# Writing out TensorE's sixteen expert turns of a two-layer encoder trunk on Trainium2

## The chip, the cores and the metric

One core of a Trainium2 chip runs the whole kernel. The metric is the device time of one execution in microseconds (us). The core has five engines that run their own instruction streams and meet at semaphores: TensorE (PE, matrix products; PEld is its loading of stationary operands), VectorE (DVE), ScalarE (ACT), GpSimd (POOL) and SyncE (SP), which here issues most of the transfers. In front of every engine stands a sequencer, which reads the instructions, waits on semaphores, computes with registers and takes branches.

## The reference, cut to what matters

The input is 256 tokens of 1024 numbers; 16 learned tokens go in front, which makes 272. Layer 0 is a convolution module, layer 1 a differential attention. After each of them comes the same kind of mixture of experts, and a layer norm after every part:

```python
def expert_step(acc, p):
    w1e, w3e, w2e, c = p
    h = jax.nn.silu(x2d @ w1e) * (x2d @ w3e)
    return acc + c[:, None] * (h @ w2e), None
```

There are 16 experts, and `c` is zero for all but two experts of a token: the router picks one of four groups and in it the two best of four experts. An expert has three matrices of float32, `w1` and `w3` of 1024 x 512 and `w2` of 512 x 1024, 2 MB each.

## The kernel before, in words

**Items and turns.** The kernel doesn't multiply every token with every expert. For each expert it collects the tokens that chose it, in items of 32 tokens. The router stage writes into `tab`, an int32 table in SBUF, for each layer the 17 bounds of 16 turns: turn t works on the items from bound t up to bound t+1. Which expert a turn works on is written beside them. Experts without a token come last, so the last turns of a layer can be empty: their two bounds are equal. How many are empty is known only when the kernel runs.

**What TensorE does in a mixture** (`mixture` at L674). After some matmuls that only keep the engine active (`keep_warm`) it gathers the first item's tokens and turns them (L681, L682). Then it goes through the turns: `expert` (L684) is a test whether the turn has items (`pe.If(hi - lo)`, L685) and around the item a loop over the turn's items (`pe.Fori(lo, hi)`, L686). An item (L635) is 64 matmuls with `w1` and `w3` (L649), the gathering of the next item (L621), two turns of the hidden values (L657), two turns of the gathered tokens (L632), and 32 matmuls with `w2` (L670). The gathering is 24 matmuls in layer 0 and 16 in layer 1, so an item has 124 or 116 matmuls, each with a weight load as an instruction of its own. Before it uses a half of a matrix, it waits for its transfer (`arrived`, L280), L646 and L668.

**How the turns are written in the program.** The code of a turn stands in the program three times, in a loop of five rounds (L689). Each round loads four bounds from `tab` into registers (`first_items`, L274, reported at L276): one TENSOR_LOAD, and for each value a register operation and a check of its range. The sixteenth turn stands behind the loop with a load of two bounds (L693). The round's number `it` is a register, and a wait for a transfer is against a value computed from it.

**The transfers.** SP loads the matrices into a ring of nine places of 2 MB, three turns ahead, in halves of 1 MB, at most four under way (`expert` L328, `later` L375). It issues the matrices of turn t once TensorE is through with turn t-3 (semaphores `h_ready` and `y_ready`). For an empty turn nothing is loaded.

**The other engines** work item by item beside TensorE: ACT takes the silu (L924) and moves results out and stores them (L932), DVE multiplies (L1307) and makes the next selection. They loop over all items of a layer without regard to turns.

**Behind the turns** TensorE goes on to `combine` (L525): for two tiles of 128 tokens it adds the scaled residual (L532) and the two gathered expert results (L535). They are gathered by POOL (L456) after the last item is stored. DVE takes over from there with the norm (L1330 to L1356), which in layer 1 ends in the output.

Of the kernel before, what the change touches and what calls it, by code (L numbers as in the profile page):

```python
# [42 lines left out]
EXPERTS = GROUPS * PER_GROUP  # L43
# [84 lines left out]
def trunk(nc, a, out):  # L128
    with ExitStack() as ctx:
# [5 lines left out]
        def sem(name):  # L135
            if name not in sems:
                sems[name] = ctx.enter_context(nc.semaphore(name))
            return sems[name]
# [133 lines left out]
        START = [E0, E1]  # L272

        def first_items(engine, l, turn, n, smallest=0):  # L274

            _, values = nc.values_load_multi_w_load_instructions(  # L276
                tab[0:1, l, bass.ds(turn, n)], engines=[engine.engine], min_val=smallest, max_val=MAX_ITEMS)
            return values
# [187 lines left out]
        def _(pe):  # L466
# [43 lines left out]
            def keep_warm(bank, n):  # L510


                for _ in range(n):
                    pe.matmul(ps[:, bank, :], ident, const[:, 0:512], start=True, stop=True)  # L514
# [97 lines left out]
            def gather(l, g, first, tiles):  # L612


                if tiles[0] == 0:
                    pe.wait_ge(sem(f"pick_ready{l}"), g + 1)
                    if not first:
                        pe.wait_ge(sem(f"xg_moved{l}"), g)
                for j in tiles:
                    for q in range(QUARTERS):  # L620
                        last = pe.matmul(ps[SLOTS * q:SLOTS * (q + 1), 2, 0:256], pick[:, j, :],  # L621
                                         tok[:, j, q * 256:(q + 1) * 256], start=(j == 0), stop=(j == TILES[l] - 1),
                                         skip_group_check=True)
                if j == TILES[l] - 1:
                    last.then_inc(sem(f"xg_ready{l}"), 1)

            def turn_gathered(l, g, first):
                pe.wait_ge(sem(f"xg_moved{l}"), g + 1)
                if not first:
                    pe.wait_ge(sem(f"xT_ready{l}"), g)  # L630
                for m in range(2):
                    last = pe.transpose(ps[:, 3, m * P:(m + 1) * P], xg[:, m * P:(m + 1) * P], ident)  # L632
                last.then_inc(sem(f"xg_turned{l}"), 1)
# [40 lines left out]
            def mixture(l):  # L674

                pe.sem_inc(sem(f"h_ready{l}"), 1)
                pe.sem_inc(sem(f"y_ready{l}"), 1)
                pe.wait_ge(sem(f"tok_ready{l}"), 2 * TILES[l])
                keep_warm(2, 8)
                pe.wait_ge(sem("tab_ready"), l + 1)  # L680
                gather(l, 0, True, range(TILES[l]))  # L681
                turn_gathered(l, 0, True)  # L682

                def expert(b, lo, hi, it):  # L684
                    with pe.If(hi - lo):  # L685
                        with pe.Fori(lo, hi) as g:  # L686
                            item(l, g, b, it)

                with pe.Fori(0, 5) as it:  # L689
                    at = first_items(pe, l, it * 3, 4)  # L690
                    for k in range(3):
                        expert(START[l] + 3 * k, at[k], at[k + 1], it)
                expert(START[l] + 45, *first_items(pe, l, EXPERTS - 1, 2), 0)  # L693

            for i in range(DIAGS):
                k, c = i % TAPS, DVE_CHUNKS + i // TAPS
# [7 lines left out]
            project_and_norm(0, PW2, cv, lambda k: pe.wait_ge(sem("normed"), k + 1))  # L706
            post_norm_and_route(0)
            mixture(0)

            combine(0)  # L710
# [102 lines left out]
            project_and_norm(1, OB, oT, lambda k: None)  # L813
            post_norm_and_route(1)
            mixture(1)
            combine(1)

# [656 lines left out]
```

## Time and profile before

| | |
|---|---|
| median of 3 runs | 827.4 us (824.4 to 828.65) |
| the profiled execution | 827.53 us, of which the span from first to last instruction is 825.4 us |
| TensorE busy | 708.4 us (86%) |
| TensorE loading weights | 458.1 us (55%) |
| VectorE, ScalarE, GpSimd busy | 310.8, 217.9, 20.4 us |
| chain of work that ended last | PE 58%, DVE 19%, DMA 13%, ACT 4%, issue 4% |
| mean granted TensorE clock | 0.939 of full speed |

The layers' mixtures stand from about 190 to 400 us and from about 626 to 804 us of the span. "Idle before" in a row is the time for which the engine had nothing to do before that group, with what ended it in an arrow; "issue" says that no semaphore of another engine ended it, but the engine's own sequencer. Rows of the sequencer carry the engine's name with a q (PEldq). The profile counts packets of each DMA queue; queues of the kind "instruction" bring program code. Kinds of rows are explained at each group.

### The profile page before, as it was taken

To read this page: it belongs to the slowest core of one execution; us is meant where nothing else is said; L and a number is where in the kernel's file an instruction comes from. 1 tells how busy PE (TensorE), PEld (TensorE's weight loads), DVE (VectorE), ACT (ScalarE), POOL (GpSimd) and SP (SyncE) were. 2 spreads that over 40 slices of the span, in tenths; PEclk is the share of its full clock that TensorE was granted. 3 is DMA by queue.
4 is the path that set the end of the run, shared out by engine and by line. 5 is a ranking of instruction groups with operands and counts; after the bars stand their busy time and mean duration, and the time that the engine had idled before them with its cause. 6 is when DMAs were issued, how large, how long until landed. Compare 5 with 4: busy or idle time off the path is not lost.

```text
span 825.4 us, 17675 instructions
## 1 busy us (share of the span) xinstructions
PE 708.4 (86%) x6878; PEld 458.1 (55%) x6879; DVE 310.8 (38%) x931; ACT 217.9 (26%) x528; POOL 20.4 (2%) x38
## 2 busy tenths in 40 slices
PE   5999989988989989895669999959976999998853
PEld 4887857744555545552248557847842555555421
DVE  0499962272222222210254106871253222222115
ACT  1211742241222212210341014564040222222130
POOL 0000000000000000000200001100000000000010
PEclk9999989989999999997769999999997999999986
DMA  9997041602799699998399100020017977919712
GB/s 299 366 393 292 3 140 33 223 0 84 275 388 394 248 396 377 362 359 304 120 361 387 66 1 1 1 102 1 1 50 279 397 272 278 357 33 363 279 59 108
DMA packets 86891, 174.44 MB, mean 211 GB/s; under 512 B 7856, under 2 KB 22041, under 8 KB 86857
## 3 DMA queue, kind: packets, MB, share of 16 engines
q1 hardware_dynamic: 72912, 157.36, 51.8%
q10 hardware_dynamic: 11673, 8.11, 3.2%
q0 software_dynamic: 2272, 8.52, 2.8%
q8 instruction: 20, 0.33, 0.2%
q14 instruction: 14, 0.11, 0.0%
HBM read 162.97 MB, written 11.01 MB: 211 GB/s over the span
## 4 chain that ended last, share of the span: by engine, by line
PE 58%; DVE 19%; DMA 13%; ACT 4%; issue 4%; SPq 1%; ACTq 0%; POOL 0%; DVEq 0%; POOLq 0%
PE ps L649 16%; DMA ring<-in_moe_w 10%; DVE work L1106 9%; PE ps L670 8%; PE ps L576 4%; PE ps L548 4%; PE ps L559 3%; PE ps L729 3%; PE ps L748 3%; PE ps L621 3%; PE ps L487 2%; PE ps L632 2%; PE ps L521 2%; DMA ring<-in_conv_w_pw 1%; DVE work L1307 1%
## 5 line engine op out<-in xcount | busy, mean ns | idle before, releaser
L649 PE MATMUL ps<-ring,work 128*32 128x256 f32 x2816 | 173.1, 400 | 28.9 <-DMA ring<-in_moe_w 15.2
L649 PEld LDWEIGHTS ps<-ring,work 128*32 128x32 f32 x2816 | 103.4, 115 | 90.8 <-issue 42.9
L838 ACT ACTIVATE work<-ps 128x256 f32<-128x256 f32 (+3 forms) x154 | 52.2, 354 | 223.4 <-PE ps L670 95.1
L1307 DVE TENSOR_TENSOR work<-work,ps 64x256 f32<-64x256 f32 x44 | 18.7, 424 | 218.1 <-ACT work L924 218.1
L670 PE MATMUL ps<-ring,work 128*32 128x256 f32 x1408 | 89.8, 383 | 0.0
L1106 DVE SCALAR_TENSOR_TENSOR work<-work,wdw 128x272 f32<-128x272 f32 x180 | 75.0, 511 | 0.0
L621 PE MATMUL ps<-tok,work 128*32 128x256 f32 x928 | 65.4, 389 | 0.0
L487 PE MATMUL ps<-xT,ring 128*128 128x272 f32 x256 | 62.4, 407 | 2.4 <-DMA ring<-in_conv_w_pw 1.8
L487 PEld LDWEIGHTS ps<-xT,ring 128*128 128x128 f32 x256 | 50.4, 198 | 13.7 <-issue 1.9
L670 PEld LDWEIGHTS ps<-ring,work 128*32 128x32 f32 x1408 | 38.9, 109 | 33.0 <-DVE work L1309 10.2
L924 ACT ACTIVATE work<-ps 64x256 f32<-64x256 f32 x44 | 16.6, 376 | 130.6 <-PE ps L649 130.6
L621 PEld LDWEIGHTS ps<-tok,work 128*32 128x32 f32 x928 | 30.7, 112 | 17.3 <-issue 3.0
L1297 DVE COPY work<-ps 128x256 f32<-128x256 f32 x46 | 19.6, 425 | 46.4 <-PE ps L632 46.4
L576 PE MATMUL ps<-xT,ring 128*128 128x272 f32 x128 | 32.2, 418 | 2.7 <-ACT xT L974 2.7
L514 PE MATMUL ps<-const 128*128 128x512 f32 x64 | 33.1, 671 | 0.0
L924 ACT ACT_TABLE_LOAD x21 | 26.9, 1283 | 20.7 <-issue 20.7
L748 PE MATMUL ps<-xT,ring 128*128 128x256 f32 x128 | 30.3, 383 | 1.4 <-ACT work L838 1.1
L576 PEld LDWEIGHTS ps<-xT,ring 128*128 128x128 f32 x128 | 26.0, 204 | 8.6 <-ACT xT L974 2.8
L548 PE MATMUL ps<-work,ring 128*128 128x272 f32 (+1 forms) x128 | 29.0, 387 | 1.4 <-ACT work L1047 0.9
L702 PE MATMUL ps<-work,tok 128*128 128x272 f32 x124 | 28.7, 393 | 1.1 <-DVE work L1094 1.1
L559 PE MATMUL ps<-work,ring 128*128 128x272 f32 (+1 forms) x128 | 29.5, 386 | 0.0
L852 ACT ACTIVATE tok<-const,wdw 128x128 f32<-128x128 f32 x62 | 23.5, 398 | 17.5 <-DVE wdw L1087 13.6
(216 smaller groups left out, 724.2 us busy)
## 6 DMA issues: line engine op xcount, KB each, us to landing
ring<-in_moe_w SPq DMA_DIRECT2D x120, 1024.0 KB, 11.8
ring<-in_conv_w_pw SPq DMA_DIRECT2D x12, 1024.0 KB, 11.8
ybuf<-work ACTq DMA_DIRECT2D x44, 128.0 KB
ybuf<-const POOLq DMA_DIRECT2D x2, 2048.0 KB, 7.8
ring<-in_kv_w_k SPq DMA_DIRECT2D x4, 1024.0 KB, 8.5
ring<-in_kv_w_v SPq DMA_DIRECT2D x4, 1024.0 KB, 10.8
ring<-in_attn_w_q SPq DMA_DIRECT2D x4, 1024.0 KB, 10.8
ring<-in_attn_w_o SPq DMA_DIRECT2D x4, 1024.0 KB, 12.2
```

What stands on the lines that cost most here:

```text
L487: last = pe.matmul(ps[:, 2 * (c % 2) + s, 0:T0], w[:, k, s, (c % 2) * P:(c % 2 + 1) * P], xT[:, k, :], start=(k == 0), stop=(k == NC_ - 1))
L514: pe.matmul(ps[:, bank, :], ident, const[:, 0:512], start=True, stop=True)
L548: last = pe.matmul(ps[:, c, 0:T], w[:, k, c * P:(c + 1) * P], src[:, k, 0:T], start=(k == 0), stop=(k == NC_ - 1))
L559: last = pe.matmul(ps[:, m_bank(c), 0:T], w[:, k, (c - 4) * P:(c - 3) * P], src[:, k, 0:T], start=(k == 0), stop=(k == NC_ - 1))
L576: last = pe.matmul(ps[:, n % banks, 0:T], w[:, k, (c % 4) * P:(c % 4 + 1) * P], src[:, k, lo:lo + T], start=(k == 0), stop=(k == NC_ - 1))
L621: last = pe.matmul(ps[SLOTS * q:SLOTS * (q + 1), 2, 0:256], pick[:, j, :], tok[:, j, q * 256:(q + 1) * 256], start=(j == 0), stop=(j == TI ...
L649: last = pe.matmul(ps[SLOTS * q:SLOTS * (q + 1), 0, 0:256], xTg[:, k, :], w[:, k, (q % 2) * 256:(q % 2 + 1) * 256], start=(k == 0), stop=( ...
L670: last = pe.matmul(ps[SLOTS * q:SLOTS * (q + 1), 1, 0:256], hT[:, k, :], w2[:, k, q * 256:(q + 1) * 256], start=(k == 0), stop=(k == 3), s ...
L748: last = pe.matmul(ps[:, 1, 0:SEQ], w[:, k, (c % 4) * P:(c % 4 + 1) * P], xT[:, k, META:T0], start=(k == 0), stop=(k == NC_ - 1))
L838: return act.activation(dst, src, ACT.Copy)
L924: act.activation(hs[64:128, :], ps[0:64, 0, 0:256], ACT.Silu).then_inc(sem(f"silu_ready{l}"), 1)
L1106: ins = dve.scalar_tensor_tensor(cv[:, c, :], glu[:, c, k:k + T0], tap(k, c), cv[:, c, :], ALU.mult, ALU.add)
```

## The change

The loop over five rounds of three turns, and the sixteenth turn behind it, are replaced by sixteen turns written out one behind the other. All 17 bounds are loaded at once, ahead of the first turn. The number of the round in the waits becomes the constant 0, and the number of the ring's place (`START[l] + 3 * turn`) is a constant in every turn, so the waits are against constants. No other engine's code is touched, and the order of TensorE's matmuls is the same.

```diff
-                with pe.Fori(0, 5) as it:
-                    at = first_items(pe, l, it * 3, 4)
-                    for k in range(3):
-                        expert(START[l] + 3 * k, at[k], at[k + 1], it)
-                expert(START[l] + 45, *first_items(pe, l, EXPERTS - 1, 2), 0)
+                at = first_items(pe, l, 0, EXPERTS + 1)
+                for turn in range(EXPERTS):
+                    expert(START[l] + 3 * turn, at[turn], at[turn + 1], 0)
```

## Rows read from the trace of the kernel before

**Rows 1.** The page: the span.
```profile
span 825.4 us, 17675 instructions
```

**Rows 2.** Chain of work that ended last, around 314: start us, us, what.
```profile
310.76 3.50 PE ps L649 x64
...
314.99 12.00 DMA ring<-in_moe_w
```

**Rows 3.** Windows in layer 0's mixture: engines' busy time, PEclk, DMA share, GB/s.
```profile
222.00:228.00 6.00, 5.82 (x101) 2.98 (x93) 1.91 (x7) 1.15 (x3) 0.00 (x0) 1.00 0.58 192
228.00:281.00 53.00, 49.38 (x800) 28.95 (x796) 11.45 (x42) 12.04 (x23) 0.00 (x0) 0.97 0.93 352
281.00:286.00 5.00, 4.82 (x81) 2.42 (x77) 1.91 (x7) 1.11 (x3) 0.00 (x0) 1.00 0.71 237
286.00:389.00 103.00, 87.19 (x1384) 51.23 (x1380) 21.00 (x77) 19.01 (x38) 0.00 (x0) 0.95 1.01 367
```

**Rows 4.** Timeline of TensorE, both mixtures: start us, us, what [idle before, what ended it].
```profile
194.66 5.35 PE L649 MATMUL ps<-ring,work 128*32 128x256 f32 x64 [2.25 <-issue]
...
245.04 5.35 PE L649 MATMUL ps<-ring,work 128*32 128x256 f32 x64 [2.59 <-issue]
...
295.31 3.66 PE L649 MATMUL ps<-ring,work 128*32 128x256 f32 x64 [2.58 <-issue]
...
381.98 3.64 PE L649 MATMUL ps<-ring,work 128*32 128x256 f32 x32 [5.54 <-DMA ring<-in_moe_w]
...
637.67 3.64 PE L649 MATMUL ps<-ring,work 128*32 128x256 f32 x32 [3.63 <-DMA ring<-in_moe_w]
...
747.46 3.66 PE L649 MATMUL ps<-ring,work 128*32 128x256 f32 x64 [1.54 <-issue]
...
778.50 5.35 PE L649 MATMUL ps<-ring,work 128*32 128x256 f32 x64 [2.17 <-issue]
```

**Rows 5.** Line 276, loads of bounds (192:195, 628:631, 745:747): ns min/median/max, first to last start.
```profile
L276 PEldq FUSED_REGOPS  x4: 146/148/160, 192.8 to 193.7; - x4
...
L276 PEldq TENSOR_LOAD <-tab x1: 535/535/535, 192.2 to 192.2; - x1
...
L276 PEldq TENSOR_LOAD <-tab x1: 1002/1002/1002, 628.2 to 628.2; - x1
...
L276 PEldq TENSOR_LOAD <-tab x1: 336/336/336, 745.2 to 745.2; - x1
```

**Rows 6.** TensorE's branches: L685, a turn's test, three stretches; L689, the loop's end.
```profile
L685 PEldq COMPARE_BRANCH  x3: 208/208/3364, 395.7 to 397.9; - x3
...
L685 PEldq COMPARE_BRANCH  x9: 207/207/336, 793.5 to 803.6; - x9
...
L685 PEldq COMPARE_BRANCH  x3: 207/207/207, 797.0 to 797.8; - x3
...
L689 PEldq COMPARE_BRANCH  x5: 76/214/216, 241.7 to 396.5; - x5
```

**Rows 7.** Window 446.6:583.8 and its code queue q8; all queues in 232.5:398 (no q8).
```profile
446.60:583.80 137.20, 124.44 (x599) 89.46 (x598) 60.49 (x167) 48.64 (x186) 8.59 (x21) 0.99 0.12 47
...
q8 instruction: 5, 0.08, 0.2%
...
q1 hardware_dynamic: 22623, 54.07, 88.4%
q10 hardware_dynamic: 2508, 2.49, 4.3%
q14 instruction: 1, 0.01, 0.0%
```

**Rows 8.** Timeline of all engines behind layer 1's mixture.
```profile
804.10 2.05 PE L532 MATMUL ps<-tok,const 128*128 128x512 f32 x2 [9.47 <-issue]
...
806.44 0.75 DVE L1330 SCALAR_TENSOR_TENSOR work<-work,small 128x512 f32<-128x512 f32 x1 [1.87 <-DMA work<-ybuf,pos_i]
...
809.58 2.72 PE L535 MATMUL ps<-work 128*128 128x512 f32 x3 [2.57 <-issue]
```

## The prediction

> **What bounds the kernel now.** I read the profile's page first, for the span of 825.4 us [rows 1]. Then the chain of waits inside the two mixtures. In layer 0 it runs on TensorE up to 314.3 us and from there on transfers of expert matrices, one behind the other [rows 2]. The windows show that this is no accident of the last stretch: the DMA share is 0.93 from 228 to 281 and 1.01 from 286 to 389, with one dip to 0.71 between [rows 3]. So in layer 0 TensorE and the transfers take turns as the bound, with little slack on either side. In layer 1 TensorE leads: it waits for a transfer only at the start (637.67) and then for its own sequencer twice, at 747.46 and 778.50 [rows 4]. Third, TensorE's timeline: which of its gaps are ended by "issue". At the end of a round of the loop they are 2.59 and 2.58 us in layer 0, 1.54 and 2.17 in layer 1 [rows 4]. These are what the change can remove. Last, the sequencer's own rows: what a load of bounds costs [rows 5] and what a branch costs [rows 6].
>
> **Removed in layer 0.** The gap of 2.59 at 245.04 goes, and with it a half-speed stretch: the 64 matmuls behind it took 5.35 us, those behind the next gap 3.66, so 1.7 more. The gap of 2.58 at 295.31 goes too, and a like one at 351. But from 286 on the transfers are the bound [rows 3], and TensorE waits 5.54 us for one at 381.98 [rows 4]. So what TensorE gains after the dip at 281 to 286 is waited away. The dip is where transfers had to wait for TensorE; its idle share is 0.29 x 5 us = 1.5 us, and that is all of the 4.3 us that can be kept.
>
> **Added in layer 0.** Seventeen values are loaded ahead of the first item instead of four. Each costs a register operation and a check: four took from 192.8 to about 194.0, so 0.30 us each, 13 x 0.30 = 3.9 us. The load itself took 0.535 us for four here, 0.336 and 1.002 us elsewhere [rows 5]. For 17 no row exists. By four loads at 0.336 and one value more it is 1.9, at least 0.54, at most 17 x 0.25 = 4.3. I take 1.9, since layer 0's bounds begin where the row of 0.535 began; that is 1.4 more. Together 5.2 us (3.9 to 7.6). TensorE stands idle meanwhile, the first turn ends later, and the transfers for the fourth turn are issued later. Nothing hides it: the transfers have slack only in the dip. Layer 0 becomes 5.2 - 1.5 = 3.7 us longer (0 to 6).
>
> **Layer 1, up to the last item.** Here the load began at 628.2 and took 1.002 us for four values. For 17 at this rate it is 4.3, the checks 17 x 0.30 = 5.1; with 0.3 of branch and loop start the first item begins at 637.9. Before, 32 matmuls ran early, and the other 32 had to wait for their transfer until 637.67 and took 3.64 at half speed, ending at 641.3. Now 64 run from 637.9 on: 5.35 us as at 245.04, or 7.3 as 2 x 3.64, so they end at 643.3 to 645.2. I take 2.6 us lost. Kept are the gaps 1.54 and 2.17 and the half-speed stretch behind the second (5.35 against 3.66): 5.4 us. Sum: 2.8 us shorter (0 to 5).
>
> **Behind the last item: the empty turns.** This is the largest term. Nine branches of L685 stand between 793.5 and 803.6 [rows 6]: nine of layer 1's turns are empty. In layer 0 three are. Before, a test of an empty turn jumped over code that the loop had run through already, and cost 0.21 us, one to the next 0.38 (797.0 to 797.8). Only one turn in a layer, the sixteenth, jumped over code never run: in layer 0 that branch took 3.364 us, in layer 1 0.336 [rows 6], followed by a gap of 2.57 us inside straight code, in which TensorE waited for nobody [rows 8]. What such a stall is, the code queue tells. From 446.6 to 583.8 TensorE ran 599 matmuls and 598 weight loads of straight code, and q8 brought 5 packets of 16 KB: one for every 250 instructions or so [rows 7]. From 232.5 to 398 TensorE looped, and q8 brought nothing, not even the block behind the loop [rows 7]. So blocks aren't fetched far ahead, however long the engine stays in a loop. A turn is 124 or 116 matmuls with as many weight loads, waits and branches, some 262 and 245 instructions: about one block. In the changed program every empty turn jumps over a block that was never fetched, into one that was never fetched, unless it is the very next.
>
> The price: I take one of the nine jumps as at hand, eight at 3.364 us, and 0.16 around each (0.38 less 0.21): 8 x 3.36 + 0.21 + 9 x 0.16 = 28.5 us, with 0.2 to the first matmul 28.7. Before, it was 804.10 - 793.5 = 10.6 [rows 8]. The first L532 comes 18.1 us later. Hidden by nothing: the gathered results were there at 806.4 (DVE used the second at 806.44), and TensorE's half of the addition is what DVE waits for next. The gap of 2.57 us goes, since the next block arrives while the engine waits for its first: 18.1 - 2.6 = 15.5 us. Its bounds: seven jumps at 3.1 and the gap gone give 10; nine at 3.7 and the gap kept give 23. In layer 0 two or three jumps miss, 7 to 10.5 us from 395.7 on, against 5.6 before. The gathered rows are waited for there anyway; I count 0, and 1.5 if all three miss.
>
> **Other edits.** Waits against constants save a register operation (some 0.04 us) in an item, in a sequencer that is ahead of its engine; nothing. In live turns code is new at every turn, but a turn lasts at least 7 us and a block is one per turn, and straight code from 446.6 to 583.8 shows the fetches hidden at such a pace; nothing, with rival C for the doubt.
>
> **Sum.** 825.4 + 3.7 - 2.8 + 15.5 = 841.8 us of span. The execution's own time was 827.53, 2.1 above its span, and 0.1 above the median. So 843.9, I say 844, 2.0% above 827.4.
>
> The Trainium skill (Runtime: NRT & Kernel Launch, section Instruction fetch mechanics) states that TensorE's instruction memory holds 2048 instructions and that kernels prefer full unrolling where possible, as branches break the sequential prefetch. Were that memory filled ahead, the empty turns would cost little; this is rival A, and the absence of q8 from 232.5 to 398 [rows 7] speaks against it.
>
> **Rival A: the skipped code is at hand (not slower).** Its place is the tail of layer 1; it decides if the fetch runs nine turns ahead while TensorE works on the live ones. Then nine jumps cost 9 x 0.38 = 3.4 us, TensorE reaches L532 at 797 and waits for ACT and for the gathered rows at 806.4; two records of L535 at about 0.9 (2.72 for three) end at 808.3 instead of 812.3, a gain of 4.0. Span 825.4 + 3.7 - 2.8 - 4.0 = 822.3, time 824.4, between 820 and 828 with the bounds of the two loads. For it: the jump of 0.336 us in layer 1. Against it: the one of 3.364.
>
> **Rival B: a miss brings the block behind it too, in time.** Then every second jump is at hand: about four fewer misses, 4 x 3.15 = 12.6 us less, time 831. For it: a jump finds the very next block where the engine has been in the last one for some microseconds. Against it: empty turns follow at 0.4 us.
>
> **Rival C: live turns stall as well.** A block boundary that isn't fetched in time costs 2.57 us, as at 809.58 [rows 8]. Layer 1 has seven live turns; four such stalls add 10 us, time 854. Against it: no such gap in any first pass of the loop.
>
> **How the numbers follow.** Forecast 0.67, A 0.16, B 0.09, C 0.08. The forecast's own range is 836 to 850, from the bounds of its terms. The whole range, 828 to 851, takes in B and the edge of A. A measurement tells 0.5% (4 us) from no change. Below 823.3 lies nearly half of A: faster 0.07. Within 0.5%, the rest of A and a little of B: same 0.11. Slower 0.82.
>
> **What would show it.** L685 on TensorE: 32 branches, of which ten or so last over 3 us, eight of them in a row behind layer 1's last item; q8 with more than 40 packets instead of 20; the idle time before the first L532 near 27 us instead of 9.47. No "issue" gaps before L649 except at the start of each mixture, there 7 us in layer 0. The DMA dip at 281 gone. If branches over empty turns stay at 0.2 us, the forecast falls and A holds.

## The result, and where the time went

The changed kernel takes 840.3 us (median of 6 runs, 838.5 to 842.7) against 826.9 of the kernel before, a ratio of 1.0176 with a 95% interval of 1.0145 to 1.0208: slower by 13.4 us. The forecast was 844, in the range 828 to 851.

The page of the changed kernel shows the same work and two other numbers that moved. TensorE is busy for 704.1 us (708.4 before), and the code queue q8 brought 44 packets where it had brought 20:

```profile
span 840.3 us, 17568 instructions
...
q8 instruction: 44, 0.72, 0.3%
```

TensorE's timeline has the gaps that answer to [rows 4] and [rows 8] (start us, us, what, idle time before):

```profile
198.94 5.29 PE L649 MATMUL ps<-ring,work 128*32 128x256 f32 x64 [6.63 <-issue]
...
246.37 3.64 PE L649 MATMUL ps<-ring,work 128*32 128x256 f32 x64
...
390.96 3.64 PE L649 MATMUL ps<-ring,work 128*32 128x256 f32 x32 [4.71 <-DMA ring<-in_moe_w]
...
641.19 6.03 PE L649 MATMUL ps<-ring,work 128*32 128x256 f32 x64 [9.10 <-issue]
...
821.84 2.05 PE L532 MATMUL ps<-tok,const 128*128 128x512 f32 x2 [26.09 <-issue]
```

The gaps at the rounds' ends are gone: where a gap of 2.59 us stood before 64 matmuls of 5.35 us (at 245.04, [rows 4]), the same matmuls at 246.37 follow without a gap and take 3.64 us. What came instead are three longer ones. Two stand at the start of the mixtures, 6.63 us in layer 0 and 9.10 in layer 1, and one of 26.09 us behind the last item of layer 1, where 9.47 stood. (A fourth, of 6.70 us behind layer 0's last item, stands where 5.04 us of waiting for ACT stood; the second experiment comes to it.) Line 276 in 190:200 and in 630:641, against [rows 5]:

```profile
L276 PEldq FUSED_REGOPS  x17: 146/146/167, 193.5 to 198.1; - x17
...
L276 PEldq TENSOR_LOAD <-tab x1: 1552/1552/1552, 191.9 to 191.9; - x1
...
L276 PEldq TENSOR_LOAD <-tab x1: 4067/4067/4067, 631.6 to 631.6; - x1
```

One load of 17 values takes 1.55 us in layer 0 and 4.07 in layer 1, and the 17 checks stretch over 4.8 us. And L685 behind the last item, first of layer 0 (398:406), then of layer 1 (794.5:821.9), against [rows 6]:

```profile
L685 PEldq COMPARE_BRANCH  x3: 458/3126/3305, 398.9 to 402.8; - x3
...
L685 PEldq COMPARE_BRANCH  x9: 224/3265/5272, 794.6 to 818.6; - x9
```

The median branch over an empty turn rose from 0.207 to 3.265 us. The chain of waits of the last stretch shows nothing else in its way:

```profile
799.76 0.59 ACT work L949 x2
800.35 21.49 issue
821.84 2.05 PE ps L532 x2
823.88 3.32 PE ps L535 x4
```

while the gathered rows had been there for long; DVE used them at 806.65 and 807.91 and then stood idle for 18.29 us, waiting for TensorE's half:

```profile
806.65 0.75 DVE L1326 SCALAR_TENSOR_TENSOR work<-work,small,tok 128x512 f32<-128x512 f32 x1 [12.30 <-DMA work<-ybuf,pos_i]
...
807.91 0.75 DVE L1328 SCALAR_TENSOR_TENSOR work<-work,small 128x512 f32<-128x512 f32 x1 [0.50 <-DMA work<-ybuf,pos_i]
...
827.67 0.70 DVE L1335 BATCH_NORM_STATS2 small<-ps 128x6 f32<-128x512 f32 x1 [18.29 <-PE ps L535]
```

The spans of the two profiled executions differ by 14.9 us (840.3 against 825.4), 1.5 more than the medians, as single executions of one kernel lie some us apart. Four places in both traces divide it:

| stretch | read from | difference | forecast |
|---|---|---|---|
| up to layer 1's load of bounds | TENSOR_LOAD at 631.6, before 628.2 | +3.4 | +3.7 |
| from there to the end of layer 1's first 64 matmuls | 647.2, before 641.3 | +2.5 | +2.6 |
| from there to the first empty turn's branch | 794.6, before 793.5 | -4.8 | -5.4 |
| from there to the end | 45.7 us, before 31.9 | +13.8 | +15.5 |

### The profile page after: what moved, and what is told of

The parts are those of the page before. It is cut to its first block, busy times and chain, and to the rows that moved or that the text cites. A ratio compares the mean times of both kernels' runs of the same rounds, so it can differ in the third digit from the quotient of the medians.

```text
span 840.3 us, 17568 instructions
## 1 busy us (share of the span) xinstructions
PE 704.1 (84%) x6878; PEld 447.2 (53%) x6878; DVE 310.6 (37%) x931; ACT 217.6 (26%) x528; POOL 20.3 (2%) x38
## 4 chain that ended last, share of the span: by engine, by line
PE 53%; DMA 21%; DVE 14%; issue 6%; ACT 4%; ACTq 1%; SPq 1%; POOL 0%; DVEq 0%; POOLq 0%
DMA ring<-in_moe_w 18%; PE ps L649 12%; PE ps L670 6%; DVE work L1104 5%; PE ps L576 4%; PE ps L548 3%; PE ps L700 3%; PE ps L559 3%; PE ps L727 3%; PE ps L746 3%; PE ps L487 2%; PE ps L621 2%; PE ps L521 2%; DMA ring<-in_conv_w_pw 1%; PE ps L632 1%
## 5 line engine op out<-in xcount | busy, mean ns | idle before, releaser
L649 PE MATMUL ps<-ring,work 128*32 128x256 f32 x2816 | 170.1, 395 | 31.1 <-issue 15.7
L649 PEld LDWEIGHTS ps<-ring,work 128*32 128x32 f32 x2816 | 95.0, 114 | 97.5 <-issue 42.1
L670 PE MATMUL ps<-ring,work 128*32 128x256 f32 x1408 | 90.0, 383 | 1.3 <-DMA ring<-in_moe_w 1.3
L670 PEld LDWEIGHTS ps<-ring,work 128*32 128x32 f32 x1408 | 38.9, 109 | 34.6 <-DVE work L1307 10.3
L487 PEld LDWEIGHTS ps<-xT,ring 128*128 128x128 f32 x256 | 49.5, 194 | 13.8 <-issue 2.6
L621 PEld LDWEIGHTS ps<-tok,work 128*32 128x32 f32 x928 | 28.7, 112 | 19.5 <-issue 3.1
L576 PE MATMUL ps<-xT,ring 128*128 128x272 f32 x128 | 32.4, 419 | 2.7 <-ACT xT L972 2.7
L532 PE MATMUL ps<-tok,const 128*128 128x512 f32 x8 | 6.3, 880 | 32.8 <-issue 32.8
L576 PEld LDWEIGHTS ps<-xT,ring 128*128 128x128 f32 x128 | 26.1, 205 | 8.7 <-ACT xT L972 2.8
L700 PE MATMUL ps<-work,tok 128*128 128x272 f32 x124 | 28.7, 393 | 1.1 <-DVE work L1092 1.1
```

What stands on the lines that cost most here:

```text
L487: last = pe.matmul(ps[:, 2 * (c % 2) + s, 0:T0], w[:, k, s, (c % 2) * P:(c % 2 + 1) * P], xT[:, k, :], start=(k == 0), stop=(k == NC_ - 1))
L576: last = pe.matmul(ps[:, n % banks, 0:T], w[:, k, (c % 4) * P:(c % 4 + 1) * P], src[:, k, lo:lo + T], start=(k == 0), stop=(k == NC_ - 1))
L649: last = pe.matmul(ps[SLOTS * q:SLOTS * (q + 1), 0, 0:256], xTg[:, k, :], w[:, k, (q % 2) * 256:(q % 2 + 1) * 256], start=(k == 0), stop=( ...
L670: last = pe.matmul(ps[SLOTS * q:SLOTS * (q + 1), 1, 0:256], hT[:, k, :], w2[:, k, q * 256:(q + 1) * 256], start=(k == 0), stop=(k == 3), s ...
L700: pe.matmul(ps[:, 6 + i // TAPS, 0:T0], diag(i), glu[:, c, k:k + T0], start=(k == 0), stop=(k == TAPS - 1)).then_inc(sem("diag_used"), 1)
```

## Experiments

**One jump over all empty turns.** The turns are nested, so that the first empty one leads straight behind the last. All else, the 17 loads too, is as in the changed kernel.

```diff
-                for turn in range(EXPERTS):
-                    expert(START[l] + 3 * turn, at[turn], at[turn + 1], 0)
+                def turns_from(turn):
+                    if turn < EXPERTS:
+                        lo, hi = at[turn], at[turn + 1]
+                        if turn < FIXED[l]:
+                            expert(START[l] + 3 * turn, lo, hi, 0)
+                            turns_from(turn + 1)
+                        else:
+                            with pe.If(hi - lo):
+                                with pe.Fori(lo, hi) as g:
+                                    item(l, g, START[l] + 3 * turn, 0)
+                                turns_from(turn + 1)
+                turns_from(0)
```

> The changed kernel with its turns nested: the first empty turn behind the fixed ones jumps over all that are left, in both layers, in one jump. The 17 loads stay. Theory (each jump over code never run costs one fetch of 3.0 to 3.8 us, whatever its length): the idle time before the first L532 of layer 1 falls from 26.1 to 4 or 5 us, one branch of L685 above 3 us in each layer; DVE's wait moves to the gathered rows, 12.9 us behind the last item, so the span falls by 17 to 18 us from 840.3 to about 822.5, ratio to the kernel before 0.996. Rival (a jump costs by its length, or everything between is fetched on the way): one jump over nine turns costs as nine jumps did, 25 us, and the time stays at 840. Second rival (the 17 values in registers or the late start make the loss): the tail changes little and most of the 13 us stay.

Measured: ratio 0.9993 to the kernel before (0.9967 to 1.0018), span 820.1 us. The branches of the nested tests, and TensorE's timeline from the last item on:

```profile
L698 PEldq COMPARE_BRANCH  x19: 72/73/3780, 246.1 to 792.3; - x19
```

```profile
791.52 1.93 PE L670 MATMUL ps<-ring,work 128*32 128x256 f32 x32
797.52 2.08 PE L532 MATMUL ps<-tok,const 128*128 128x512 f32 x2 [4.06 <-ACT work L961]
802.69 2.07 PE L535 MATMUL ps<-work 128*128 128x512 f32 x2 [3.09 <-DMA work<-ybuf,pos_i]
```

The idle time before L532 falls from 26.09 to 4.06 us, and it is ACT that ends it. One jump over nine turns costs 3.78 us, about what a stalled jump over one turn cost, so a jump costs neither by its length nor by what lies between. The tail's loss grows with the number of stalled jumps. What is left of the change, late starts and saved gaps, comes out even with the kernel before (0.9993, where 0.996 was expected).

**The same in layer 0 alone.** `turns_from` for layer 0, the plain list of sixteen for layer 1.

```diff
+                if l == 0:
+                    turns_from(0)
+                else:
+                    for turn in range(EXPERTS):
+                        expert(START[l] + 3 * turn, at[turn], at[turn + 1], 0)
```

> The same one jump, but in layer 0 only; layer 1 keeps nine jumps. Layer 0's three jumps took 458, 3126 and 3305 ns. Theory (they are hidden behind ACT and the gathered rows): the first L532 of layer 0 comes some 2 us earlier, relative to the last L670, but L535 still waits for the gathered rows and the first L576 stands within 0.5 us of 428.7; the whole time stays at 840 within 3. Rival (they are on the path): 3 us less or more.

Measured, in two executions only: ratio 1.0175 (1.0110 to 1.0239), as the changed kernel's 1.0176. Its timeline in layer 0:

```profile
396.70 1.07 PE L670 MATMUL ps<-ring,work 128*32 128x256 f32 x16
402.82 2.08 PE L532 MATMUL ps<-tok,const 128*128 128x512 f32 x2 [5.04 <-ACT work L965]
407.61 3.78 PE L535 MATMUL ps<-work 128*128 128x512 f32 x4 [2.71 <-DMA work<-ybuf,pos_i]
...
426.58 2.63 PE L576 MATMUL ps<-xT,ring 128*128 128x272 f32 x5 [2.70 <-ACT xT L988]
```

In the changed kernel the last L670 begins at 398.52, the first L532 at 406.30 and the first L576 at 428.69. From the last L670 the first L532 thus moved from 7.8 to 6.1 us, but L576 only from 30.2 to 29.9. In the kernel before it was 29.9 as well (395.37 to 425.26). The jumps behind layer 0's last item were hidden behind the gathered rows but for 0.3 us. The first L576 stands 2.1 us earlier than in the changed kernel, not the 0.5 expected at most, and most of that (1.8 us) is so at the last L670 already. Of these 1.8 us 0.4 are from ahead of the mixture; the other 1.4 arise in the live turns, which differ only in how their tests are nested. The run with one exit in both layers shows the same (1.5 us), and so do the last two runs below, against each other (1.6 us). No run shows why.

**Thirteen more values loaded in the kernel before.** The loop stays; only the load is added.

```diff
+                first_items(pe, l, 4, EXPERTS - 3)
                 with pe.Fori(0, 5) as it:
                     at = first_items(pe, l, it * 3, 4)
```

> The kernel before, with its loop, and only a load of 13 more values (not used) ahead of it in each mixture. Theory (the load and its checks delay the first item, and the transfers hand it on): layer 0's first item starts 4.5 to 5.5 us later, layer 0's end 3 to 5 later as its transfers have only the dip at 281 to give; layer 1's first item ends 2 to 3 us later; in all 6 to 8 us slower, 834, ratio 1.008. Rival (the late start is hidden, since the transfers bound layer 0 anyway and layer 1 waits for its first): within 2 us of the kernel before.

Measured: ratio 1.0068 (1.0043 to 1.0093), 5.6 us, somewhat under the 6 to 8 expected. Its first groups of L649 in both layers, and its first L535 behind layer 1:

```profile
199.68 1.08 PE L649 MATMUL ps<-ring,work 128*32 128x256 f32 x8 [7.14 <-issue]
...
642.47 1.08 PE L649 MATMUL ps<-ring,work 128*32 128x256 f32 x8 [9.71 <-issue]
...
810.28 3.55 PE L535 MATMUL ps<-work 128*128 128x512 f32 x4
```

Layer 0 begins 5.0 us later than at 194.66 [rows 4], and its last L670 begins 5.2 us later (400.56 against 395.37). So the late start isn't hidden by the transfers that bound layer 0 later on. One gain came with it by chance: four matmuls of L535 stand together, without the gap of 2.57 us that [rows 8] has among them. Most likely the added instructions moved the place where a block of code ends; that isn't shown, but the 5.6 us hold this gain of some 2.6 us, and the loads alone cost more.

**A loop of two rounds of six turns, and four turns behind it.**

```diff
-                with pe.Fori(0, 5) as it:
-                    at = first_items(pe, l, it * 3, 4)
-                    for k in range(3):
-                        expert(START[l] + 3 * k, at[k], at[k + 1], it)
-                expert(START[l] + 45, *first_items(pe, l, EXPERTS - 1, 2), 0)
+                with pe.Fori(0, 2) as it:
+                    at = first_items(pe, l, it * 6, 7)
+                    for k in range(6):
+                        expert(START[l] + 3 * k, at[k], at[k + 1], it * 2)
+                at = first_items(pe, l, 12, 5)
+                for k in range(4):
+                    expert(START[l] + 3 * (12 + k), at[k], at[k + 1], 0)
```

> A loop of two rounds of six written-out turns, and the last four turns behind it. Empty turns 7 to 11 of layer 1 jump over code that the first round has run or jumped through with work in it (live turns 0 to 5; their second round is the same code), turns 12 to 15 over code never run. Theory (newness decides, not the number of turns or the length of a jump): turns 7 to 11 cost 0.2 us each, the last four 3.3 us each but perhaps one; the first L532 of layer 1 comes some 17 us after the last item's end (5 x 0.4, two loads of 7 and 5 values together 5 us, 10 to 13 for the four). Rival (a jump over a written-out turn costs 3 us wherever it is): 27 to 30 us.

Measured: ratio 1.0079 (1.0042 to 1.0115). Four of layer 1's five empty turns inside the loop (796.8:798.3; the fifth took 0.327 us), those behind it (801:811), and the first L532:

```profile
L685 PEldq COMPARE_BRANCH  x4: 207/211/215, 796.9 to 798.0; - x4
...
L685 PEldq COMPARE_BRANCH  x4: 224/1655/4132, 802.0 to 806.1; - x4
...
810.42 2.04 PE L532 MATMUL ps<-tok,const 128*128 128x512 f32 x2 [12.44 <-issue]
```

The code that the first round has brought is jumped over in 0.21 us, in the same execution in which code never run costs up to 4.13. That makes newness of the code the cause, not the writing-out itself. The tail was shorter than expected, 12.4 us instead of 17 from the last item to L532, as only two of the last four jumps stalled (2.88 and 4.13 us). One thing nobody expected stands at the end of layer 0's first round, the branch back over six turns, with the matmuls behind it and the code queue in 285:302:

```profile
L689 PEldq COMPARE_BRANCH  x1: 6972/6972/6972, 290.0 to 290.0; - x1
...
L689 PEldq COMPARE_BRANCH  x1: 216/216/216, 777.1 to 777.1; - x1
...
301.68 2.94 PE L649 MATMUL ps<-ring,work 128*32 128x256 f32 x22 [10.95 <-issue]
...
q8 instruction: 3, 0.05, 1.4%
```

In layer 0 the first turn's code was no longer there after six turns and was fetched again. The gap of 10.95 us takes in this branch and behind it the load of seven bounds (1.73 us) and their checks (2.1 us); in layer 1, whose turns are shorter, the same branch took 0.216 us.

**Each turn loads its own bound, turns nested.**

```diff
+                def turns_from(turn, lo):
+                    if turn < EXPERTS:
+                        hi, = first_items(pe, l, turn + 1, 1)
...
+                            with pe.If(hi - lo):
+                                with pe.Fori(lo, hi) as g:
+                                    item(l, g, START[l] + 3 * turn, 0)
+                                turns_from(turn + 1, hi)
+                turns_from(0, 0)
```

> Sixteen turns written out, nested so that the first empty turn jumps over the rest, and each turn loads its own upper bound just ahead of its test (the lower bound is the last turn's upper one; the first is 0). Theory (the change has two costs, the 17 loads ahead of the first item and the jumps over code never run, and one gain, the gaps at the rounds' ends): both costs are gone and the gain stays. First item of layer 0 at about 194 instead of 198.9, no gap above 0.3 us between turns, since the branch, one load (0.3) and its check (0.3) fit into the last 1.0 or 1.9 us of matmuls; layer 1's first item as before the change; no long stall behind the last item. Against the kernel before: 2 us from layer 0, 5 from layer 1, 4 from the tail, 11 in all, ratio 0.987 (0.983 to 0.991). Rival (single loads cannot hide: a TENSOR_LOAD waits until the engine is idle, as the gaps at the rounds' ends suggest): a gap of some 1.5 us at each of 18 turn ends, ratio above 1.0.

Measured: 813.6 us, ratio 0.9869 (0.9837 to 0.9901), as expected (0.987). This is faster than both kernels. TensorE's first group of items in layer 0, and its waits in 188:400 that are put down to the sequencer:

```profile
191.60 3.66 PE L649 MATMUL ps<-ring,work 128*32 128x256 f32 x64 [0.90 <-DVE work L1305]
...
PE ps L649 <- issue: 3.8, 10, 0.5
```

The first item begins 3.1 us earlier than in the kernel before (194.66, [rows 4]). Of these, 1.7 are from ahead of the mixture, where this execution was earlier already (the first L632 at 190.26 instead of 191.98), and 1.35 are the idle time, 0.90 us instead of 2.25. The 64 matmuls then take 3.66 us instead of 5.35. From the first L632 to the first L576 layer 0 took 228.6 us, 4.7 less than before (233.3), where 2 were expected: the expectation had left out that the first matmuls would run faster. A load of one value behind a turn costs at most 0.5 us, ten times in layer 0, where transfers bound; in layer 1 no such gap is listed.

**Each turn loads its own bound, nine jumps kept.** As the run before, but with the plain list of turns.

```diff
+                lo = 0
+                for turn in range(EXPERTS):
+                    hi, = first_items(pe, l, turn + 1, 1)
+                    expert(START[l] + 3 * turn, lo, hi, 0)
+                    lo = hi
```

> The changed kernel with each turn loading its own bound, but all empty turns jumped over one by one. Theory: the start is as in the run with nested turns (first item of layer 0 near 194), the tail of layer 1 as in the changed kernel, plus up to 0.6 us for each empty turn's load where the fetch does not hide it: 27 to 33 us from the last item to L532. Span 832 to 838, ratio to the kernel before 1.010 to 1.017. If the late start is no cost, the ratio stays at 1.0176 or above.

Measured: ratio 1.0077 (1.0042 to 1.0113), a little under the 1.010 to 1.017 expected, which its interval reaches. The first L532 of layer 1 and the nine branches ahead of it (785:813):

```profile
813.10 2.04 PE L532 MATMUL ps<-tok,const 128*128 128x512 f32 x2 [26.93 <-issue]
...
L685 PEldq COMPARE_BRANCH  x9: 224/2705/4745, 785.7 to 810.2; - x9
```

The idle time is that of the changed kernel (26.93 against 26.09), but the median branch is 0.56 us shorter: the single loads mostly vanish in the time of the fetches. The changed kernel's ratio is 1.0176, so loading all 17 bounds at once costs about 1.0% or 8 us, known to some 4 us by the two intervals. And against the nested version (0.9869) it is the price of the jumps, 2.1% or 17 us, 1.6 of which are the unexplained ones in layer 0's live turns.

## Why the prediction was right, and where its terms were off

**What bounds the kernel.** Right. With the gap at 295.31 gone, layer 0 gained nothing behind 286; TensorE waited the gain away before transfers, 14.8 us in four waits where it had been 8.8 in two. The windows, against [rows 3]:

```profile
222.00:228.00 6.00, 5.99 (x106) 3.22 (x98) 1.60 (x6) 0.76 (x2) 0.00 (x0) 1.00 0.27 100
228.00:281.00 53.00, 51.74 (x867) 27.94 (x868) 12.96 (x50) 13.15 (x25) 0.00 (x0) 1.00 0.97 366
281.00:286.00 5.00, 4.82 (x80) 2.38 (x76) 1.90 (x7) 0.77 (x2) 0.00 (x0) 1.00 0.88 302
286.00:392.00 106.00, 88.70 (x1384) 46.48 (x1380) 20.99 (x77) 19.01 (x38) 0.00 (x0) 0.93 0.99 359
```

The dip at 281 to 286 is filled in large part, from 0.71 to 0.88, where the forecast had it gone. The late start shows where the transfers wait for the first turns to end: in 222 to 228 (0.58 to 0.27) and ahead of it in 199 to 205 (0.52 to 0.01).

The last transfer that layer 0 waits for let TensorE go at 390.96. In the kernel before it was at 388.87:

```profile
388.87 2.89 PE L649 MATMUL ps<-ring,work 128*32 128x256 f32 x32 [3.25 <-DMA ring<-in_moe_w]
```

So of the 4.3 us by which layer 0 started later, the transfers handed on 2.1, and 2.2 were kept, where the forecast had 5.2 less 1.5. Against that stand two terms that it had put at nothing: the last item took 1.1 us longer, as its matmuls ran slower behind the wait (3.64 us for these 32 instead of 2.89), and the tail 0.3. That the sum came out at 3.4 us, beside 3.7, is in part luck.

**The loads.** Bounded well, and sized near. Layer 0's took 1.55 us (1.9 taken), layer 1's 4.07 (4.3), and a check 0.28 to 0.29 instead of 0.30. So the first item of layer 0 came 4.3 us later, not 5.2 (the forecast's terms, 3.9 and 1.4, make 5.3). The three runs that vary the start (13 more values, and each turn's own load with and without the jumps) show that it costs.

**The saved gaps of layer 1.** 4.8 us against 5.4: a part was waited away at the last live turn, 0.4 and 0.8 us for its transfers (lines L649 and L670), which the sum had not counted.

**The empty turns.** The mechanism was right: a stall for code at each jump over code never run, shown by one jump instead of nine (0.9993), by code run before (0.21 us), and by the code queue, which brings 7 packets in 794:822, one for each stalled jump. But the term was counted and priced wrongly. Forecast were eight stalls of 3.36 us; there were seven, at 3.6 on average, and one of them was long. The stretches 795:805.8, 806:806.4 and 806.3:822:

```profile
L685 PEldq COMPARE_BRANCH  x3: 3037/3417/3800, 795.1 to 802.0; - x3
...
L685 PEldq COMPARE_BRANCH  x2: 224/2748/5272, 805.9 to 806.3; - x2
...
L685 PEldq COMPARE_BRANCH  x4: 3025/3298/5272, 806.3 to 818.6; - x4
```

One jump of 0.224 us in the middle found its code, and the next then took 5.272, two for 5.5 us. In sum the first L532 came 27.2 us behind the first branch, not 28.7, and the gap of 2.57 us inside `combine` [rows 8] was gone as forecast: the tail lost 13.8 us, not 15.5. Why one jump took 2 us longer than the others wasn't tested; the code queue's packet for it begins 3 us after the branch, elsewhere it is 0.5 to 1.2. A long one stands beside the one that found its code in every run with such jumps, mostly behind it, but in the last run ahead of it (4.75 us).

**Hidden costs.** The three jumps of layer 0 were counted at 0 and cost 0.3 us: from the last L670 to the first L576 it was 30.2 us, and 29.9 both before the change and with one exit in layer 0. New code in live turns was counted at 0, and it was: q8 brought 11 packets in 232.5:398, where it had brought none [rows 7], and no wait for the sequencer stands there.

```profile
q1 hardware_dynamic: 23315, 55.45, 91.1%
q10 hardware_dynamic: 2508, 2.49, 4.3%
q8 instruction: 11, 0.18, 0.4%
q14 instruction: 1, 0.01, 0.0%
```

**The rivals.** A (the skipped code is at hand) fell with the first branches of 3 us. B (a stall brings the next block too) holds for one jump of eight, and that one bought nothing. C (live turns stall) didn't occur. Had the skipped code been at hand, the time would have been near that of A (824, 0.4% under the kernel before): the same turns with one exit, whose one stall in layer 1 ends before ACT is ready, stand level with it.

The Trainium skill (Runtime: NRT & Kernel Launch, section Instruction fetch mechanics) says that a taken branch whose target isn't in the current window of two pages has to wait for a fetch. On the fetch the trace agrees, with 3.0 to 5.3 us for each stalled jump behind layer 1's last item in the changed kernel. On the two pages it doesn't: in the kernel before, three turns ran round and round, some 786 instructions or three blocks by the prediction's count, and q8 brought nothing [rows 7].

## What to carry to other kernels

A branch of TensorE cost 0.2 us here where its target had been run lately, and mostly 3 to 4 us where it hadn't, whatever the distance. So code that is written out should be left by one jump where the rest is known to be empty, and skipped stretches should not follow one another. Registers are loaded where the engine has work queued, one at a time, not all ahead of the first: here the two together turned 1.8% slower into 1.3% faster. And a gain in a stretch that transfers bound is to be counted at the slack of the transfers, not at the engine's gaps.

## What the runs showed of the hardware that was not expected

- A loop can be too long to be kept. Six turns of layer 0 (124 matmuls and weight loads each, by estimate 6 x 262, some 1,570 instructions) were fetched anew behind the branch back, which took 6.97 us; six turns of layer 1 (116 each, by estimate 6 x 245, some 1,470) were kept, 0.216 us and no packet of q8 from 777 to 799. If the length decides, the limit for a loop of TensorE lies between; no other length was tried.
- A TENSOR_LOAD's time depends on more than the number of its values. Seventeen took 1.55 us in layer 0 and 4.07 in layer 1, and the same again with one exit (1.56 and 4.07); four took 0.336, 0.535 or 1.00, one alone mostly 0.30 in either layer. It goes with the place in the table. What the rule is wasn't tested.
- Code brought by one jump isn't enough for the next one. Of the changed kernel's nine jumps in layer 1 two found their code, the first (0.338 us) and one in the middle (0.224 us), and each was followed by a stall.
